# Expert stage of a float32 diffusion backbone: no drains per weight chunk, four chunk copies, a later wait for stored rows

## What was changed

TensorE no longer drains and counts `w_used` after a chunk; SyncE waits on `y_done` for the chunk's last `down` in its place, with the nb and b0 of all experts read first and the loop over experts written out. TensorE's chunks are grouped as one copy, a loop of six over two copies, and one copy. VectorE waits for `y_free` in the first `add` that copies, and not ahead of the expert's first block. ScalarE starts the load of the first block before it waits for the constants.

```diff
+        def experts_of(eng):
+            nb = [eng.value_load(CT[0:1, 0, e:e + 1], min_val=2, max_val=HB) for e in range(NE)]
+            b0 = [eng.value_load(CT[0:1, 1, e:e + 1], min_val=0, max_val=MAXB - 2) for e in range(NE)]
+            return list(zip(nb, b0))
...
-            with sp.Fori(0, NE) as e:
-                with sp.Fori(0, FC // 2) as i:
+            at = experts_of(sp)
...
+            def used(e, f):
+                nb, b0 = at[e]
+                sp.wait_ge(y_done, b0 * (FC * 2) + (f + 1) * (nb * 2) + 2)
+                sp.sem_inc(passed_sp, 1)
+
+            for e in range(NE):
+                for s in range(2):
+                    if e:
+                        used(e - 1, FC - 2 + s)
+                    weights(e, s, s)
+                with sp.Fori(1, FC // 2) as i:
                     for s in range(2):
-                        f = i * 2 + s
-                        sp.wait_ge(w_used, e * FC + f + 1)
...
+                        used(e, i * 2 + s - 2)
+                        weights(e, i * 2 + s, s)
...
-                def chunk(s, lo, first, final):
+                def chunk(s, lo, count, first=False, final=False):
+                    pe.wait_ge(w_in[s], count * 48)
                     if first:
                         turned(b0)
                     up(b0, s, 0, 0, lo)
                     if not first:
                         down(1 - s, lo - 1)
-
-                        nc.tensor.drain().then_inc(w_used, 1)
-                    if first:
+                    else:
                         turn((b0 + 1).with_bounds(min_val=1, max_val=MAXB - 2))
...
-                chunk_in(0, b0 * FC, True, e * (FC // 2) + 1)
-                chunk_in(1, b0 * FC + nb, False, e * (FC // 2) + 1)
-                with pe.Fori(1, FC // 2 - 1) as i:
-                    lo = pe.snap(b0 * FC + nb * (i * 2), min_val=0, max_val=MAXB * FC)
-                    chunk_in(0, lo, False, e * (FC // 2) + i + 1)
-                    chunk_in(1, lo + nb, False, e * (FC // 2) + i + 1)
-                lo = pe.snap(b0 * FC + nb * (FC - 2), min_val=0, max_val=MAXB * FC)
-                chunk_in(0, lo, False, (e + 1) * (FC // 2))
-                chunk_in(1, lo + nb, False, (e + 1) * (FC // 2), True)
+                own = e * (FC // 2)
+                chunk(0, pe.snap(b0 * FC, min_val=0, max_val=MAXB * FC), own + 1, first=True)
+                with pe.Fori(1, FC // 2) as i:
+                    lo = pe.snap(b0 * FC + nb * (i * 2 - 1), min_val=0, max_val=MAXB * FC)
+                    chunk(1, lo, i + own)
+                    chunk(0, lo + nb, i + own + 1)
+                chunk(1, pe.snap(b0 * FC + nb * (FC - 1), min_val=0, max_val=MAXB * FC), own + FC // 2, final=True)
                 down(1, (b0 + nb) * FC - 1, True)
-                nc.tensor.drain().then_inc(w_used, 1)
...
-            act.wait_ge(const_in, 32)
...
             load(0)
+            act.wait_ge(const_in, 32)
             take(0)
...
-            def add(j, n, first):
+            def add(j, n, first, e):
+                if first:
+                    dve.wait_ge(y_free, e + 1)
...
-                dve.wait_ge(y_free, e + 1)
                 chunk(0, b0 * FC, True)
```

More of the change, by code:

```diff
@@ L2313, in experts @@
         w_in = [m.sem(f"w_in{s}") for s in range(2)]
-        w_used = m.sem("w_used")
         x_in, tr_done, ht_a, ht_v = (m.sem(n) for n in ("x_in", "tr_done", "ht_a", "ht_v"))
@@ L2324, in experts @@
         block = ctx.enter_context(nc.Block())
+        def experts_of(eng):
+            nb = [eng.value_load(CT[0:1, 0, e:e + 1], min_val=2, max_val=HB) for e in range(NE)]
+            b0 = [eng.value_load(CT[0:1, 1, e:e + 1], min_val=0, max_val=MAXB - 2) for e in range(NE)]
+            return list(zip(nb, b0))
         def expert(eng, e):
-            nb = eng.value_load(CT[0:1, 0, bass.ds(e, 1)], min_val=2, max_val=HB)
-            b0 = eng.value_load(CT[0:1, 1, bass.ds(e, 1)], min_val=0, max_val=MAXB - 2)
+            pick = slice(e, e + 1) if isinstance(e, int) else bass.ds(e, 1)
+            nb = eng.value_load(CT[0:1, 0, pick], min_val=2, max_val=HB)
+            b0 = eng.value_load(CT[0:1, 1, pick], min_val=0, max_val=MAXB - 2)
             return nb, b0
@@ L2342, in _, with weights @@
             w2v = w2.rearrange("e (f h p) n -> e f p h n", p=P, h=HU)
-            with sp.Fori(0, NE) as e:
-                with sp.Fori(0, FC // 2) as i:
-                    for s in range(2):
-                        f = i * 2 + s
-                        sp.wait_ge(w_used, e * FC + f + 1)
[L2348 to L2351, removed]
+            at = experts_of(sp)
+            def weights(e, f, s):
+                fv = f if not isinstance(f, int) else None
+                pick = [w[e, f] if fv is None else w[e, bass.ds(fv, 1)].rearrange("a p k n -> p (a k) n") for w in (w1v, w3v, w2v)]
+                for W, src in zip((W1, W3, W2), pick):
+                    sp.dma_start(W[:, s], src).then_inc(w_in[s], 16)
+            def used(e, f):
[8 more added lines that the diff above has]
+                with sp.Fori(1, FC // 2) as i:
+                    for s in range(2):
+                        used(e, i * 2 + s - 2)
+                        weights(e, i * 2 + s, s)
         @block.gpsimd
@@ L2369, in _ @@
                 store(e)
-        def nb_last(eng):
-            return eng.value_load(CT[0:1, 0, NE - 1:NE], min_val=2, max_val=HB)
         @block.tensor
         def _(pe):
-            pe.sem_inc(w_used, 2)
             pe.sem_inc(y_done, 2)
@@ L2437, in chunk @@
                         up(b0, s, 1, j, lo + j)
-                def chunk_in(s, lo, first, count, final=False):
-                    pe.wait_ge(w_in[s], count * 48)
-                    chunk(s, lo, first, final)
-                chunk_in(0, b0 * FC, True, e * (FC // 2) + 1)
-                chunk_in(1, b0 * FC + nb, False, e * (FC // 2) + 1)
-                with pe.Fori(1, FC // 2 - 1) as i:
-                    lo = pe.snap(b0 * FC + nb * (i * 2), min_val=0, max_val=MAXB * FC)
-                    chunk_in(0, lo, False, e * (FC // 2) + i + 1)
-                    chunk_in(1, lo + nb, False, e * (FC // 2) + i + 1)
-                lo = pe.snap(b0 * FC + nb * (FC - 2), min_val=0, max_val=MAXB * FC)
-                chunk_in(0, lo, False, (e + 1) * (FC // 2))
-                chunk_in(1, lo + nb, False, (e + 1) * (FC // 2), True)
+                own = e * (FC // 2)
[5 more added lines that the diff above has]
+                chunk(1, pe.snap(b0 * FC + nb * (FC - 1), min_val=0, max_val=MAXB * FC), own + FC // 2, final=True)
                 down(1, (b0 + nb) * FC - 1, True)
-                nc.tensor.drain().then_inc(w_used, 1)
         @block.scalar
         def _(act):
-            act.wait_ge(const_in, 32)
             def load(row):
@@ L2489, in _ @@
                         silu(lo + i, h)
-            total = act.value_load(CT[0:1, 1, NE - 1:NE], min_val=0, max_val=MAXB - 2) + nb_last(act)
-            act.wait_ge(x_in, total * 16 + 32)
+            nb, b0 = expert(act, NE - 1)
+            act.wait_ge(x_in, (b0 + nb) * 16 + 32)
             act.sem_inc(passed_act, 1)
@@ L2531, in chunk @@
                         hidden_after(0, lo)
-                        add(nb - 1, lo - 1, second)
+                        add(nb - 1, lo - 1, second, e)
                     if first:
@@ L2539, in chunk @@
                             take((b0 + j + 1).with_bounds(min_val=1, max_val=MAXB - 2))
-                        add(j - 1, lo + j - 1, first)
+                        add(j - 1, lo + j - 1, first, e)
                         hidden0(1, lo + j)
@@ L2552, in _ @@
                     chunk(1, lo + nb, False)
-                add(nb - 1, (b0 + nb) * FC - 1, False)
+                add(nb - 1, (b0 + nb) * FC - 1, False, e)
 def build(nc, a, out):
```

## The computation

```python
D_MODEL, D_FF_EXPERT, N_EXPERTS, TOP_K = 1024, 3584, 8, 2
def moe_swiglu(t, w_router, w1, w3, w2):
    logits = (t @ w_router).astype(jnp.float32)
    top_v, top_i = lax.top_k(logits, TOP_K)
    gates = jax.nn.softmax(top_v, axis=-1).astype(t.dtype)
    e_flat = top_i.reshape(-1)
    order = jnp.argsort(e_flat)
    tok = order // TOP_K
    xs = t[tok]                                   # rows sorted by expert
    sizes = jnp.bincount(e_flat, length=N_EXPERTS).astype(jnp.int32)
    h = jax.nn.silu(lax.ragged_dot(xs, w1, sizes)) * lax.ragged_dot(xs, w3, sizes)
    y = lax.ragged_dot(h, w2, sizes) * gates.reshape(-1)[order][:, None]
    return jnp.zeros_like(t).at[tok].add(y)
```

## Baseline

| what | value |
|---|---|
| time, median of 3 runs | 10095.67 us |
| time of the profiled execution | 10098.84 us |
| span of the profiled execution | 10097.2 us |
| granted clock of TensorE, mean | 0.971 |
| TensorE matmuls busy | 9570.0 us (95%) |
| VectorE busy | 2655.0 us (26%) |
| ScalarE busy | 1243.5 us (12%) |
| first to last `up` matmul of the experts | 4463.1 to 9982.3 us |
| `up` matmuls, 32256 of them | 3720.3 us |
| `down` matmuls, 4032 of them | 1814.5 us |

### One profiled run, no edit

How to read it: one execution, slowest core, us unless ns; L and a number is a source line. 1 busy time by engine, 2 the same in 40 slices (tenths; PEclk the granted TensorE clock), 3 DMA queues, 4 the chain that set the end, 5 groups by cost and what they waited for, 6 DMA issues and landing times. The chain is left out here.

```text
span 10097.2 us, 131874 instructions
## 1 busy us (share of the span) xinstructions
PE 9570.0 (95%) x51190; PEld 6593.5 (65%) x51191; DVE 2655.0 (26%) x5576; ACT 1243.5 (12%) x3269; POOL 338.9 (3%) x524
## 2 busy tenths in 40 slices
PE   9975999999999998989999999999999999999995
PEld 3444677544444443458788788878788788788784
DVE  1136444333222324531111111111111111111113
ACT  1124233220000002220100100000100100100001
POOL 0010000022000000010000000000000000000002
PEclk9986999999999999989999999999999999999997
DMA  5312000259100002232211211122211211211224
GB/s 202 123 51 87 4 5 5 72 195 385 66 22 19 19 19 75 93 134 92 96 56 62 73 50 50 50 84 75 81 63 50 83 53 59 83 51 62 79 100 179
DMA packets 435310, 809.42 MB, mean 80 GB/s; under 512 B 24220, under 2 KB 304844, under 8 KB 428192
## 3 DMA queue, kind: packets, MB, share of 16 engines
q1 hardware_dynamic: 370598, 562.48, 16.2%
q0 software_dynamic: 59040, 224.13, 5.6%
q10 hardware_dynamic: 5472, 19.93, 0.6%
HBM read 573.91 MB, written 232.54 MB: 80 GB/s over the span
## 5 line engine op out<-in xcount | busy, mean ns | idle before, releaser
L2387 PEld LDWEIGHTS ex_psH<-ex_xt,ex_w 128*128 128x128 f32 x32256 | 3696.3, 193 | 381.1 <-issue 381.1
L2387 PE MATMUL ex_psH<-ex_xt,ex_w 128*128 x32256 | 3720.3, 276 | 100.8 <-issue 75.8
L2397 PE MATMUL ex_psY<-ex_w,ex_a 128*128 128x512 f32 x4032 | 1814.5, 593 | 6.2 <-DVE ex_a L2511 6.2
L2511 DVE TENSOR_TENSOR ex_a<-ex_s,ex_psH 128x128 f32<-128x128 f32 x1008 | 290.1, 288 | 4531.4 <-PE ex_psY L2397 3263.5
L550 PE MATMUL de_ps<-de_ht,de_w 128*128 128x512 f32 x2816 | 1222.9, 592 | 0.0
L2397 PEld LDWEIGHTS ex_psY<-ex_w,ex_a 128*128 128x128 f32 x4032 | 727.5, 190 | 730.7 <-issue 730.7
L550 PEld LDWEIGHTS de_ps<-de_ht,de_w 128*128 128x128 f32 x2816 | 534.9, 190 | 672.5 <-issue 672.5
L2476 ACT ACTIVATE ex_s<-ex_psH 128x128 f32<-128x128 f32 x1008 | 279.3, 277 | 5044.3 <-PE ex_psH L2387 5044.3
L566 PE MATMUL de_ps<-de_w,de_a 128*128 128x512 f32 x1408 | 622.0, 594 | 18.0 <-DVE hx_h L716 18.0
L2521 DVE TENSOR_TENSOR ex_ya<-ex_psY,ex_ya 128x512 f32 x936 | 602.9, 685 | 25.4 <-PE ex_psY L2397 25.4
L231 PE MATMUL en_psO<-en_w,en_ht 128*128 128x512 f32 (+1 forms) x1152 | 501.3, 592 | 2.0 <-ACT en_ht L273 2.0
(11 more groups left out here) (328 smaller groups left out, 4536.7 us busy)
## 6 DMA issues: line engine op xcount, KB each, us to landing
ex_w<-in_o_w SPq DMA_DIRECT2D x336, 1024.0 KB, 7.6
xs<-de_zero POOLq DMA_DIRECT2D x130, 512.0 KB, 32.6
ys<-de_zero POOLq DMA_DIRECT2D x130, 512.0 KB, 32.9
en_ch<-in_w_mod SPq DMA_DIRECT2D x48, 1024.0 KB, 4.9
de_w<-in_e_w SPq DMA_DIRECT2D x66, 512.0 KB, 5.8
ex_x<-xs ACTq DMA_DIRECT2D x38, 512.0 KB, 3.6
ys<-ex_ya POOLq DMA_DIRECT2D x36, 512.0 KB, 9.5
proj<-en_o POOLq DMA_DIRECT2D x18, 1008.0 KB, 4.1
```

Of the source, the lines that this page charges most:

```text
L2387: last = nc.tensor.matmul(psH[:, h, q * P:(q + 1) * P], W[:, s, k, h * P:(h + 1) * P], XT[:, k, bass.ds(at, P)], start=k == 0, stop=k == K ...
L2397: last = nc.tensor.matmul(psY[:, c], A[:, h], W2[:, s, h, c * BANK:(c + 1) * BANK], start=h == 0, stop=h == HU - 1)
L2511: nc.vector.tensor_tensor(A[:, h], S[:, h], psH[:, h, P:2 * P], ALU.mult).then_inc(a_done, 1)
```

## Forecast, written ahead of the run

The prediction took TensorE to bound the experts. From 10095.7 us it subtracted 56 us for drains and 28 us for the late wait with its low clock, giving 10011.7, so 10012 us, range 9984 to 10032.

## On the chip

Faster: a run takes 1.3% less time than it did.

The changed kernel takes 9970.83 us against 10097.95 us before (medians of 4 runs each), a ratio of 0.9872 with an interval of 0.9857 to 0.9888: 127 us faster. The forecast was 10012 us, in a range of 9984 to 10032. The direction was right, the gain half as large again as forecast.

What follows compares the result with a forecast made beforehand.

Steps and rivals of the forecast that it cites:

- The pause at an expert's start: TensorE, start of an expert: 7.40 us pause stays since the loop still jumps back; up to 50 us more if saved.
- not the drain: TensorE, start of an expert: the 7.40 us looks like reading nb and b0 and fetching code after the jump back.
- Drains: TensorE, chunk boundaries: each drain costs 0.40 + 0.10 = 0.50 us, 112 in all, so 56 us go.
- The late wait: VectorE, start of an expert: moved behind a block, the wait finds rows stored; 21.8 us and 6 us low clock, together 28.
- what other engines do early or late is not on the path: Experts: TensorE's matmuls run without a gap inside a chunk, so only what stalls TensorE counts; no size given.
- The clock: TensorE, matmuls after the wait at an expert's start: 1.5 us of low clock at the fourth, 6 us over six starts.
- SyncE's sixteen reads: SyncE, at the start: worth some us either way, as is ScalarE's earlier load; taken as zero.
- The way to a slower kernel: TensorE, loop over two middle copies: a pause at each jump back, 6 x 8 x 7.4 = 355 us, ending about 10365 us.

## Review

### Why the prediction was right in direction and too small

**The main cause.** The change brought 127 us, and most of it at the seven places where one expert follows another: by the traces they took 209.2 us before and take 124.7 us now, 84.5 us less. The 91 drained chunk boundaries inside experts gave 46.4 us more, and some 6 us were lost ahead of the first expert's stores. The starts were bound by the stores: VectorE waited until the rows of the expert before were stored, and TensorE with it. This is VectorE's wait in the kernel before (us in total, times, longest):

```profile
DVE ex_a L2511 <- POOLq L2367: 121.9, 7, 20.0
```

As long as that wait stood ahead of the first block, the starts took 209 to 216 us with drains or none and with four copies or six. Moved behind a block it alone brought them to 178.2 us and the kernel from 10100.3 to 10070.5 us; only then did copies and drains count there, and without both it is 124.7 us, 53.5 us less again.

**The pause at an expert's start, taken as staying since the loop still jumps back: this step failed.** The prediction put this term at nothing, and it is what the forecast lacks: behind the moved wait, four copies and no drains together were worth the 53.5 us, the drains' removal alone 19.7 (178.2 to 158.5) and four copies alone 23.1 (178.2 to 155.1). The forecast gain of 84 us, with 53.5 more, less 3.5 for the seven last drains, which are in both, and less 7 for SyncE's reads, is by this estimate 127 us.

The rows of the drain and of the pause were told apart rightly by size (104 gaps of 0.24 us, 7 of some 7.2), but "not the drain" was wrong of the 7.2, and that the loop jumps back was no reason for them to stay. The drain holds TensorE's queue until the last matmul is through; then come the instruction fetch and then the reads of nb and b0. At the fourth start the pause was 2.45 us with six copies and no drain, 2.68 with the drain and four copies, 7.40 with both, and none with neither. Of what the queue has to do there, some 3.7 us run hidden under the expert's last `down`. The read of nb began 0.5 us after that `down` began in the changed kernel, 4.0 with six copies added, 4.4 with the drains added and 8.0 with both, in the kernel before. The two delays, 3.5 and 3.9 us, add up there (7.4); each by itself was mostly hidden under the `down`, and together they were not. The reads were slower as well: nb took 0.999 us and b0 0.648 in the kernel before, 0.30 each in the other three.

The jump back wasn't what cost; its target no longer being held was: from 4500 to 9860 us the engines fetched 67 instruction packets before, 66 to 68 in each run with six copies and 4 in each with four. 67 packets over seven starts are 9.6 of 16 KB, so by an estimate from these rows four of six copies are about 6.4. The Trainium skill (Runtime: NRT & Kernel Launch, Instruction fetch mechanics) gives TensorE's instruction memory as 128 KiB, refilled in blocks of 16 KiB, which are 8 blocks. By the estimate the trace agrees: a loop over that size is fetched each time and a loop under it is not. The same section of the Trainium skill says that a taken branch whose target lies outside the current two pages forces a fetch; the jump over some 6 packets back, made without a packet, doesn't bear that out for TensorE. No run lengthened the code at an equal number of copies, so the threshold itself wasn't measured.

**Drains, 0.50 us at each of 112 places, 56 us: right in the unit, not in the count at a start.** Inside an expert 91 boundaries gave 46.4 us, 0.51 each. At a start the last drain is worth nothing beside the early wait (212.4 us without it against 209.2 with it) and 20 to 30 us over seven starts beside the late one (158.5 against 178.2 us with six copies, 124.7 against 155.1 with four). With the drains gone but six copies and the early wait kept, the kernel took 10064.0 us against 10107.2 us, 43 us less; SyncE's new code, which costs some 7 us, is in that.

**The late wait, 28 us: right for this move alone, which measured 30 us, wrong as a term of the sum.** It did find the rows stored, as forecast: VectorE waits for the stores in one place only, for 2.2 us. But the prediction said that what other engines do early or late is not on the path, and at a start the stores are. In the kernel before TensorE's wait showed as 21.8 us because the pause of 7.4 us ran out ahead of it within the same 20 us in which the stores landed. With the early wait put back into the changed kernel it was 89.5 us, and the time 10060.4 us: undoing the late wait costs 90 us there, where adding it to the kernel before brought 30.

**The clock.** The prediction gave it 6 us, by the 32 matmuls behind the wait alone; behind the six waits they took some 8 us longer in all. The pause lowered it too: after 7.40 us of idleness 32 `up` matmuls took 6.17 us, after the 4.96 us wait 5.25, and 3.74 with no idleness before them. The granted clock was 0.76 over the 20 us around it, a mixture of the two levels (1.2 and 2.4 GHz), and 1.00 in the changed kernel, which never idles there for over 1 us. The Trainium skill (TensorE: Matmul & The Clock Gate, Part 1) says that a hardware block gates this clock by how busy the engine has recently been, and these rows agree. Behind the seven pauses the slow matmuls came to 15 us over seven times 3.74. In the kernel before those 15 us, like the pauses, stood ahead of the wait for the stores, so they counted only once that wait was moved.

**SyncE's sixteen reads, taken as zero: wrong by some 7 us.** SyncE now reads nb and b0 of all experts before the first weights. Its second constant and its first weights, after and then before:

```profile
4453.81 0.43 SPq L2343 DMA_DIRECT2D ex_mod<-cols  x1
4463.38 55.06 SPq L2353 DMA_DIRECT2D ex_w<-in_o_w  x9
```

```profile
4449.55 0.42 SPq L2339 DMA_DIRECT2D ex_mod<-cols  x1
4450.68 0.41 SPq L2349 DMA_DIRECT2D ex_w<-in_o_w  x1
```

The weights are issued 9.6 us after the constant, and 1.1 us before the change. TensorE waits 15.2 us for them and not 3.2. From SyncE's first load to the first `up` it is 21.2 us against 13.9, and so in all eight kernels: 21.1 to 21.3 us in the five with the new code, 13.9 to 14.2 in the three with the old. ScalarE's earlier load is in these five too; no run changed SyncE or ScalarE alone. SyncE's first load came 4.2 us later in the changed kernel's trace, but it lies anywhere from 4446 to 4459 us in the eight, with no order by the code.

**The way to a slower kernel**, a pause at each jump of the loop over the two middle copies, 355 us (which with the forecast of 10011.7 makes 10367 us and not 10365), did not come: the changed kernel has 0.2 us of such gaps in one place. The jumps of that loop go back over two copies, and those of the loop over experts over four; neither fetched its target anew.

### What to carry to other kernels

Losses that stand one behind the other don't add up when one of them waits for something outside: find what ends last (here the store of the rows before) and move that first. Alone, the three parts measured 43 us (no drains, with SyncE's new code), 30 us (late wait) and 0 us (four copies), 73 in all, and together they brought 127. And treat a drain ahead of a jump or a register read as more than its visible gap: it also stops the queue from running ahead of the engine, which had hidden fetch and reads; the count of instruction packets in the profile tells whether a loop is fetched anew each time round.

### What the runs showed of the hardware that was not expected

- The fetch of a jump's target and a drain cost more together than apart: 7.4 us of idle TensorE against 2.45 and 2.68, though the moments at which the queue got on add up plainly (3.5 and 3.9 us of delay, 7.4 together). In the kernel before the read of nb took 0.999 us while weights and rows were moving at 327 GB/s, and 0.30 us in the runs that reached it sooner.
- Of the 9.6 packets that an expert fetches only one moved within the pause; the engine went on while the others came.
- With four copies 4 instruction packets moved over the experts and with six 66 to 68, with or without drains.
- In the kernel before, four copies in place of six, which removes 31 us of visible pauses (75.8 to 44.4 us), left the time the same within 0.13%.
